# Mixing eight expert rows and the shared expert's row on TensorE, and filling the scan's chunk layout with copies inside SBUF

## What was changed

- TensorE takes all eight gated rows, and the shared output as a ninth product with the identity matrix: 18 products of 128x512 per tile where there were 10. The sum stays in PSUM, in four pairs of banks used in turn, and ScalarE and VectorE read it there. VectorE's three gated additions and its addition of the PSUM sum are gone.
- VectorE makes the diagonals of tiles 0 and 1 first, and those of tile n+2 behind the residual of tile n. `mix_mm` now counts twice per tile: after the fourth gated row and after the eighth. GpSimd waits for it in halves before it gathers into the buffers that tile n-2 used.
- Two tiles of the shared output, and behind layer 0 the four rows of the next norm, are loaded before the last expert rows are written; the other tiles of the shared output are loaded when the first tile's gathered rows are there.
- Each finished tile of the scan's input is copied from SBUF to SBUF into its 16 partitions of `HC`. The DRAM array `h1_d` is gone. `HC` and the scan's temporaries exchange places, and the second half of the gate weights no longer waits for the transposes out of `HC`.

```diff
--- before.py
+++ after.py
...
@@ -181,8 +180,8 @@
         OS = [work(4096, D), work(5120, D)]
         SUM = [work(n * D, D) for n in range(AT)]
         GB = [[RING[:, (8 * k + m) * D:(8 * k + m + 1) * D] for m in range(TOP_K)] for k in range(2)]
-        NROW = [RING[:, (16 + k) * D:(17 + k) * D] for k in range(4)]
-        DIAG = [[ROWS[:, k, m * P:(m + 1) * P] for m in range(MIX)] for k in range(2)]
+        NROW = [work(a, D) for a in (6144, 11296, 12320, 13568)]
+        DIAG = [[ROWS[:, k, m * P:(m + 1) * P] for m in range(TOP_K)] for k in range(2)]
         SG = [work(7168, FE), work(7424, FE)]
         UP = [ROWS[:, 2 + k, AT * P:AT * P + FE] for k in range(2)]
         GTE = ROWS[:, 2, 0:AT * N_EXP].rearrange("p (t e) -> p t e", t=AT)
...
@@ -266,15 +265,15 @@
...
         VST = ring[:, 0:(NCH + 1) * Q].rearrange("p (s q) -> p s q", q=Q)
-        HC = ring[:, 12416:12416 + L * D].rearrange("p (t n) -> p t n", t=L)
-        TEMP = ring[:, 20608:24576]
+        HC = ring[:, 16384:16384 + L * D].rearrange("p (t n) -> p t n", t=L)
+        TEMP = ring[:, 12416:16384]
         U = work(0, GROUPS * NCH).rearrange("p (g c) -> p g c", g=GROUPS)
         TZ = work(6144, GROUPS * P).rearrange("p (g n) -> p g n", g=GROUPS)
         KKS = work(14336, 8 * 240)[0:GI, :].rearrange("p (g n) -> p g n", g=8)
@@ -283,7 +282,7 @@
         WW = [tx[:, k * 1024:(k + 1) * 1024] for k in range(4)]
         WT = TEMP[:, 1024:2048].rearrange("p (k n) -> p k n", k=8)
         HG = [TEMP[:, 2560 + k * 512:3072 + k * 512] for k in range(2)]
-        HS = [work(6144 + n * D, D) for n in range(AT)]
+        HS = SUM
         CCF = [tx[:, k * 2304:(k + 1) * 2304].rearrange("p (d n) -> p d n", d=2) for k in range(2)]
         CC = [m.rearrange("p d (q j i) -> p d q j i", q=QB, i=GI) for m in CCF]
         BBF = [tx[:, 4608 + k * 256:4864 + k * 256].rearrange("p (d n) -> p d n", d=2) for k in range(2)]
...
@@ -417,33 +416,38 @@
             sp.wait_ge(S(g + "rows_free"), Z("rows_free") + 1)
             for k in range(2 if l == 0 else 1):
                 sp.dma_start(row(2 + k), mod_d[l, k:k + 1, 5 * D:6 * D].to_broadcast((P, D))).then_inc(S(g + "rows_in"), 16)
-            sp.wait_ge(S(g + "all_written"), Z("all_written") + 1)
             for k in range(2):
                 sp.wait_ge(S(g + f"so_out{k}"), Z(f"so_out{k}") + NT // 2 * 16)
-            for n in range(NT):
+
+            def shared_sum(n):
                 sp.dma_start(SUM[n], so_d[l][n * P:(n + 1) * P, :]).then_inc(S(g + f"so_in{n}"), 16)
 
+            for n in range(2):
+                shared_sum(n)
+            if l == 0:
+                for k, (q, r) in enumerate([(1, 0), (0, 0), (1, 1), (0, 1)]):
+                    sp.dma_start(NROW[k], mod_d[1, r:r + 1, q * D:(q + 1) * D].to_broadcast((P, D))).then_inc(S("s_rows"), 16)
+            sp.wait_ge(S(g + "all_written"), Z("all_written") + 1)
+            sp.wait_ge(S(g + "row_in0"), Z("row_in0") + 16 * TOP_K)
+            for n in range(2, NT):
+                shared_sum(n)
+
 
         def s5_sp(sp):
-            for k, (q, r) in enumerate([(1, 0), (0, 0), (1, 1), (0, 1)]):
-                sp.dma_start(NROW[k], mod_d[1, r:r + 1, q * D:(q + 1) * D].to_broadcast((P, D))).then_inc(S("s_rows"), 16)
-            for t in range(LT):
-                sp.wait_ge(S("m_x_ready"), CT + t + 1)
-                sp.dma_start(x2_d[t * P:(t + 1) * P, :], X[:, CT + t, :]).then_inc(S("s_x_out"), 16)
-            for t in range(AT):
-                sp.wait_ge(S("s_h_ready"), B("s_h_ready") + t + 1)
-                sp.dma_start(h1_d[t * P:(t + 1) * P, :], HS[t]).then_inc(S(f"s_h_out{t % 2}"), 16)
-            sp.wait_ge(S("s_x_out"), B("s_x_out") + 16 * LT)
-
             def load_w(n):
                 sp.dma_start(WW[n % 4], w_d[n]).then_inc(S(f"s_w_in{n % 4}"), 16)
 
-            for n in range(2):
-                load_w(n)
-            for k in range(2):
-                sp.wait_ge(S(f"s_h_out{k}"), B(f"s_h_out{k}") + AT // 2 * 16)
-            sp.dma_start(HC[0:LC, :, :], h1_d[N_CTX:N_ALL, :].rearrange("(c t) n -> c t n", t=L)).then_inc(S("s_hc_in"), 16)
-            sp.dma_start(HC[LC:NCH, :, :], h1_d[0:N_CTX, :].rearrange("(c t) n -> c t n", t=L)).then_inc(S("s_hc_in"), 16)
+            for t in range(AT):
+                if t >= CT:
+                    sp.wait_ge(S("m_x_ready"), t + 1)
+                    sp.dma_start(x2_d[(t - CT) * P:(t - CT + 1) * P, :], X[:, t, :]).then_inc(S("s_x_out"), 16)
+                sp.wait_ge(S("s_h_ready"), B("s_h_ready") + t + 1)
+                c = (t - CT if t >= CT else LT + t) * P // L
+                sp.dma_start(HC[c:c + P // L, :, :].rearrange("c t n -> c (t n)"), HS[t]).then_inc(S("s_hc_in"), 16)
+                if t == 1:
+                    for n in range(2):
+                        load_w(n)
+            sp.wait_ge(S("s_x_out"), B("s_x_out") + 16 * LT)
             for n in range(2, 4):
                 load_w(n)
             sp.dma_start(DROW, I["s5_d"].to_broadcast((P, D))).then_inc(S("s_d_in"), 16)
@@ -488,7 +492,6 @@
             xr = x2_d.rearrange("(c t) n -> t c n", t=L)
             for t in range(L):
                 sp.dma_start(X[(t % 2) * LC:(t % 2 + 1) * LC, t // 2, :], xr[t]).then_inc(S("s_xr_in"), 16)
-            sp.wait_ge(S("s_yt_tp"), B("s_yt_tp") + L)
             for w in range(2):
                 sp.dma_start(WG[1][:, :, w, :], wg[:, :, w, 1, :]).then_inc(S("s_wg_in1"), 16)
             sp.wait_ge(S("x3_ready"), B("x3_ready") + LT)
@@ -765,17 +768,21 @@
             for n in range(NT):
                 pe.wait_ge(S(g + "diag_ready"), Z("diag_ready") + n + 1)
                 pe.wait_ge(S(g + f"row_in{n % 2}"), Z(f"row_in{n % 2}") + 16 * TOP_K * (n // 2 + 1))
-                if n >= 2:
-                    pe.wait_ge(S(g + "sum_ready"), Z("sum_ready") + n - 1)
+                pe.wait_ge(S(g + f"so_in{n}"), Z(f"so_in{n}") + 16)
+                if n >= 4:
+                    pe.wait_ge(S(g + "x_ready"), Z("x_ready") + n - 3)
                 for half in range(2):
-                    for k in range(MIX):
-                        mm = nc.tensor.matmul(PS[:, 2 * (n % 2) + half, :], DIAG[n % 2][k], GB[n % 2][k][:, half * 512:(half + 1) * 512],
-                                              start=k == 0, stop=k == MIX - 1)
-                mm.then_inc(S(g + "mix_mm"), 1)
+                    nc.tensor.matmul(PS[:, 2 * (n % 4) + half, :], ident[:, :], SUM[n][:, half * 512:(half + 1) * 512], start=True, stop=False)
+                for k in range(TOP_K):
+                    for half in range(2):
+                        mm = nc.tensor.matmul(PS[:, 2 * (n % 4) + half, :], DIAG[n % 2][k], GB[n % 2][k][:, half * 512:(half + 1) * 512],
+                                              start=False, stop=k == TOP_K - 1)
+                    if k in (TOP_K // 2 - 1, TOP_K - 1):
+                        mm.then_inc(S(g + "mix_mm"), 1)
 
         def s5_pe(pe):
 
-            pe.wait_ge(S("s_hc_in"), B("s_hc_in") + 32)
+            pe.wait_ge(S("s_hc_in"), B("s_hc_in") + 16 * AT)
             for n in range(GROUPS // 4):
                 if n >= 4:
                     pe.wait_ge(S("s_u_ready"), B("s_u_ready") + n - 3)
@@ -1108,8 +1115,8 @@
                             body(i, False)
             output(1, act.snap(bodies * 2, min_val=1, max_val=2 * most), act.snap(bodies * 32, min_val=32, max_val=32 * most))
             for n in range(NT):
-                act.wait_ge(S(g + "sum_ready"), Z("sum_ready") + n + 1)
-                A(act.activation(junk[:, :], SUM[n], ACT.Square, accum_out=ss[:, n:n + 1]))
+                act.wait_ge(S(g + "mix_mm"), Z("mix_mm") + 2 * (n + 1))
+                A(act.activation(junk[:, :], bank2(2 * (n % 4)), ACT.Square, accum_out=ss[:, n:n + 1]))
                 act.activation(sd[:, n:n + 1], ss[:, n:n + 1], ACT.Sqrt, scale=1.0 / D, bias=eps[:, 0:1]).then_inc(S(g + "o_sd"), 1)
                 if l == 0 and n:
                     x_norm(n - 1)
...
@@ -1444,24 +1451,18 @@
             v.wait_ge(S(g + "all_written"), Z("all_written") + 1)
             v.wait_ge(S(g + "rows_in"), Z("rows_in") + (32 if l == 0 else 16))
 
-            def sums(n):
+            def gates(n):
                 if n >= 2:
-                    v.wait_ge(S(g + "mix_mm"), Z("mix_mm") + n - 1)
-                for k in range(MIX):
+                    v.wait_ge(S(g + "mix_mm"), Z("mix_mm") + 2 * (n - 1))
+                for k in range(TOP_K):
                     ins = v.tensor_scalar(DIAG[n % 2][k], ident[:, :], G8[:, n, k:k + 1], None, ALU.mult)
                 ins.then_inc(S(g + "diag_ready"), 1)
-                v.wait_ge(S(g + f"so_in{n}"), Z(f"so_in{n}") + 16)
-                v.wait_ge(S(g + f"row_in{n % 2}"), Z(f"row_in{n % 2}") + 16 * TOP_K * (n // 2 + 1))
-                for k in range(MIX, TOP_K):
-                    W(v.scalar_tensor_tensor(SUM[n], GB[n % 2][k], G8[:, n, k:k + 1], SUM[n], ALU.mult, ALU.add))
```

(35 more changed lines are left out.)

## The computation

```python
# moe_ffn, end: gates is (T, 8), dest says where an expert's output row lies
y = out[dest] * sw[:, None].astype(out.dtype)
routed = jax.ops.segment_sum(y, stok, num_segments=T)
return routed + swiglu(tok, sh_gate, sh_up, sh_down)
...
# reference, behind the mixture of layer i
x_ctx = x_ctx + mod_ctx[5] * rms_norm(f_ctx, norm_g[i, 3])
x_lat = x_lat + mod_lat[5] * rms_norm(f_lat, norm_g[i, 3])
...
# and ahead of the mixer of the next layer (here the scan)
h_lat = modulate(rms_norm(x_lat, norm_g[i, 0]), mod_lat[0], mod_lat[1])
h_ctx = modulate(rms_norm(x_ctx, norm_g[i, 0]), mod_ctx[0], mod_ctx[1])
```

## The kernel as it stood

| what | value |
|---|---|
| time, median of 3 runs | 3066.37 us (3063.06 to 3074.1) |
| the profiled execution's own time | 3072.05 us |
| its span in the profile | 3070.3 us |
| PE busy | 2507.1 us (82% of the span) |
| DVE busy | 979.6 us (32%) |
| ACT busy | 542.2 us (18%) |
| POOL busy | 1298.7 us (42%) |
| mean DMA rate | 262 GB/s |

### Profiler output for the unedited kernel

How to read it: one execution, slowest core, us unless ns; L and a number is a source line. 1 busy time by engine, 2 the same in 40 slices (tenths; PEclk the granted TensorE clock), 3 DMA queues, 4 the chain that set the end, 5 groups by cost and what they waited for, 6 DMA issues and landing times.

```text
span 3070.3 us, 35102 instructions
## 1 busy us (share of the span) xinstructions
PE 2507.1 (82%) x11363; PEld 1137.9 (37%) x11363; DVE 979.6 (32%) x2334; ACT 542.2 (18%) x911; POOL 1298.7 (42%) x1420
## 2 busy tenths in 40 slices
PE   5568889998899999999995637268688989998865
PEld 1034444445333333333332227263343333333322
DVE  4232333334222222222221537931351222222114
ACT  1021222222111111111110135110211111111110
POOL 0000989600266666666665400000014566665553
PEclk9789999999999999999997859688889999999987
DMA  9961962313778988898887755434149999999976
GB/s 339 386 216 60 364 250 90 119 51 156 291 266 319 369 301 323 322 324 337 280 300 263 250 157 171 128 122 129 52 182 368 412 406 348 358 407 389 370 295 223
DMA packets 265312, 805.67 MB, mean 262 GB/s; under 512 B 98223, under 2 KB 111151, under 8 KB 210863
## 3 DMA queue, kind: packets, MB, share of 16 engines
q0 software_dynamic: 145056, 553.88, 47.8%
q1 hardware_dynamic: 120188, 250.92, 23.2%
HBM read 987.55 MB, written 135.76 MB: 366 GB/s over the span
## 4 chain that ended last, share of the span: by engine, by line
PE 61%; DMA 19%; DVE 10%; issue 6%; POOL 1%; ACT 1%; SPq 0%; POOLq 0%; DVEq 0%; ACTq 0%
PE ps L733 20%; DMA sb_ring<-w_up,sb_widg 11%; PE ps L717 9%; PE ps L234 4%; DMA sb_ring<-ada_w 4%; PE ps L865 4%; PE ps L772 4%; PE ps L1017 3%; PE ps L949 2%; PE ps L906 2%; PE ps L987 2%; PE ps L986 2%; PE ps L992 1%; PE ps L682 1%; DVE sb_rows L336 1%
## 5 line engine op out<-in xcount | busy, mean ns | idle before, releaser
L733 PE MATMUL ps<-sb_ring,sb_work 128*64 128x512 f32 x3648 | 851.2, 621 | 100.5 <-DMA sb_ring<-w_up,sb_widg 96.1
L733 PEld LDWEIGHTS ps<-sb_ring,sb_work 128*64 128x64 f32 x3648 | 281.8, 143 | 655.3 <-issue 605.5
L717 PE MATMUL ps<-sb_ring,sb_work 128*64 128x512 f32 x1824 | 416.5, 598 | 2.1 <-DVE sb_work L1408 2.1
L1776 POOL TENSOR_TENSOR sb_work<-sb_work,sb_rows 128x256 f32<-128x256 f32 x10 | 7.7, 766 | 725.0 <-ACT sb_rows L1061 725.0
L1761 POOL DMA_INDIRECT sb_rows<-scratch_f,sb_idxg x118 | 118.4, 1004 | 403.6 <-DVE sb_idxg L1365 392.6
L1767 POOL DMA_INDIRECT sb_ring<-w_gate,sb_widg x228 | 236.2, 1036 | 73.2 <-issue 73.2
L1767 POOL DMA_INDIRECT sb_ring<-w_up,sb_widg x228 | 227.8, 999 | 69.5 <-issue 69.5
L1767 POOL DMA_INDIRECT sb_ring<-w_down,sb_widd x224 | 222.2, 992 | 68.2 <-issue 67.6
L1425 DVE TENSOR_TENSOR sb_work<-sb_work,ps 128x256 f32<-128x256 f32 x114 | 48.0, 421 | 565.1 <-ACT sb_work L1096 565.1
L717 PEld LDWEIGHTS ps<-sb_ring,sb_work 128*64 128x64 f32 x1824 | 120.8, 136 | 212.7 <-issue 199.1
L1373 DVE SCALAR_TENSOR_TENSOR sb_work<-sb_iota_b,sb_work 128x384 bf16<-128x384 bf16 (+1 forms) x236 | 134.0, 568 | 204.1 <-issue 184.5
(11 more groups left out here) (334 smaller groups left out, 3079.6 us busy)
## 6 DMA issues: line engine op xcount, KB each, us to landing
scratch_o<-sb_work POOLq DMA_DIRECT2D x228, 256.0 KB, 10.4
sb_ring<-ada_w SPq DMA_DIRECT2D x24, 2048.0 KB, 14.6
scratch_o<-sb_work SPq DMA_DIRECT2D x34, 1024.0 KB, 4.9
sb_x<-scratch_cc SPq DMA_DIRECT2D x16, 1152.0 KB, 5.3
scratch_w<-sb_x SPq DMA_DIRECT2D x32, 256.0 KB, 2.8
sb_ring<-w_gate SPq DMA_DIRECT2D x8, 1024.0 KB, 10.3
sb_ring<-w_up SPq DMA_DIRECT2D x8, 1024.0 KB, 12.4
sb_ring<-w_down SPq DMA_DIRECT2D x8, 1024.0 KB, 14.3
```

The lines of the kernel that those rows point to most:

```text
L717: mm = nc.tensor.matmul(PS[h * HB:(h + 1) * HB, 4 + half, :], HHT[u][:, j, h * HB:(h + 1) * HB], dn_rhs(2 * u + h, j, half), start=j == 0, ...
L733: mm = nc.tensor.matmul(PS[h * HB:(h + 1) * HB, 2 + u, :], XT[u][:, j, h * HB:(h + 1) * HB], gu_rhs(2 * u + h, j), start=j == 0, stop=j == ...
```

## Forecast, written ahead of the run

The bound was the chain through six tiles behind layer 0: products end near 1771 us, about 9 us of tail and 5 us of copy start the scan at about 1785 instead of 1820 us, 35 us saved. Predicted 3032 us, between 3018 and 3050.

## Timing with the edit

New time over old: 0.9943, so faster.

The changed kernel took 3057.34 us (median of 20 runs, 3036.45 to 3070.57). The kernel before took 3075.35 us (median of 20 runs, 3058.62 to 3095.55, its first three among them), 9 us more than the median of those three. The ratio is 0.9943, 95% interval 0.9925 to 0.9962: 17.5 us less, between 12 and 23 us. The changed kernel is faster, but by half of what was forecast, and the time lies above the range of 3018 to 3050 us.

A forecast was written before the change was run, and what follows sets the result against it.

The forecast's parts named there:

- The start of the first tile: Behind layer 0, the first tile's gathered rows land at about 1675 us instead of 1684.2, competing with 2 MB less of loads.
- six tiles' products in 96 us without a wait, and about 105 us with the tail: Mixing behind layer 0: six tiles' products take about 96 us, ending near 1771 us; the last tile's tail adds about 9 us.
- The price of a tile: Mixing: eighteen products per tile take about 15.9 us at the full clock; VectorE's remaining work, about 7 us, hides under them.
- a milder miss: Mixing: a gather that doesn't keep 16 us per tile of 4 MB, costing 10 to 15 us; no chance of its own.
- one copy at about 5 us: Hand-over to layer 0's scan: one copy inside SBUF, about 5 us, in place of a 6.0 us store and 17.7 us load.
- The end of the program: Behind layer 1: gathers some 4 us earlier, four tiles 66 instead of 59 us, tail 2 us less; sum zero, within 3 us.
- The rival with the lower clock level: TensorE stays at 1.2 GHz, ten tiles take about 32 instead of 16 us each, near 3190 us; slower overall given 0.03.
- The base: Whole kernel before the change: 3066.4 us, the median of three runs, from which the forecast subtracted its saving.

## Looking back

### Why the gain was half of the forecast

- **What the gain is made of.** The changed kernel is 0.57% faster, 17.5 us, and the main cause is two changes in the transfers, not the new sums. With the copies in place and the loads beside the gathers, the stretch from the last expert rows of layer 0 to the scan took 196.4 us with the new sums and 194.6 us with the old. First, only 1 MB of the shared output and the norm's rows are loaded before the last expert rows are written, and nothing else beside the first gathers, so the first product starts 20.9 us behind the last write instead of 30.9. With those loads put back beside the gathers it was 31.1 us. Second, all of the scan's chunks are in SBUF 10.0 us behind the last scan input instead of 24.3. With the old sums and only the copies, the stretch from the last expert rows to the scan fell from 208.4 to 194.6 us, and with the whole change to 184.5 us.
- **The start of the first tile came out right, in part by luck.** It was forecast about 9 us earlier, because 2 MB less of other loads would stand beside the first gathers. It came 10.0 us earlier, but the change takes 5 MB away: six loads of the shared output and four of the norm's rows, 512 KB each, were issued beside the gathers before, and none in the changed kernel.
- **The step that failed first: six tiles' products in 96 us without a wait, and about 105 us with the tail.** The price of a tile was right: eighteen products were forecast at 15.9 us and take 15.45 us at the full clock, and VectorE's 6.8 us hide under them. But in the kernel as changed the sixth tile's gathered rows came late. TensorE waited 3.57 us (6.75 us in a second trace of the same mixing), then was granted 0.55 of its clock in the next 6.8 us, and its first products and the rest of the tile took 18.7 instead of 15.45 us. The mixing took 111.2 us, as long as before (111.0). The forecast had a late gather as a milder miss, but looked for its cause in the gathers' own 4 MB per tile. The cause is the copies of the scan's input inside SBUF: with the scan's input sent through DRAM again and all else changed, there was no wait, the clock stayed at 1.00, the products took 95.2 us, and the mixing 104.8. With the copies kept, but 3 MB of tables and residuals moved out of the mixing, the wait was 1.67 us and the stretch 177.9 instead of 184.5 us.
- **The second term that was mis-sized: one copy at about 5 us.** It took 10.0 us. By itself, with empty queues, the same copy of 512 KB into 16 partitions lands after 6.6 us; a copy between 128 partitions takes 2.9 and the store to DRAM 2.6 us. The other 3.4 us are put down to its company, without a run that takes it apart: the fifth tile's copy and a residual's store were issued 2.7 and 2.1 us ahead of it in the same queues, and the first of four loads for the scan 5.2 us behind it. With the residual's store moved behind it, it took 8.5 us. The forecast's 5 us went by a store's 6.0 us, a transfer of another form.
- **Why 16 partitions are slow.** The Trainium skill, page "SBUF — State Buffer", section "Door 1: The DMA port swizzle", states that partitions 0 to 15 reach 4 of the 16 DMA ports of SBUF, with a limit of about 109 GB/s against 436 for 128 partitions. The Trainium skill, same page, section "The DMA setup-cost knee", gives a roughly fixed 2 us for every transfer. By these two, 512 KB would take an estimated 6.8 us into partitions 0 to 15 and 3.2 us into 128; the 6.6 and 2.9 us measured with empty queues agree within 0.3 us.
- **The two missed terms are the difference within the stretch.** 35 us were forecast there and 24 measured: 6 lost in the mixing, 5 in the copy. The halves don't add either: alone they saved 19.6 us (new sums, load order, and the scan's first tables loaded earlier) and 13.8 us (copies), together 33.4, and both at once 23.9. Beside the fast sums, the copies win 10.9 us at the end and lose 6.4 us on the way. By the second trace of the changed kernel's mixing, which took 114.4 instead of 111.2 us, they lose 9.6 us, so what they are worth there lies near 1.5 to 4.5 us.
- **The end of the program was right: nothing won, nothing lost.** Forecast were gathers 4 us earlier, four tiles 7 us longer and a tail 2 us shorter. The first product came 2.5 us earlier, the four tiles took 63.7 instead of 58.7 us, and what follows them 8.3 instead of 10.7 us. From the last write to the end it was 92.8 us after 92.6.
- **The rival with the lower clock level fell.** The forecast's way to a loss was that TensorE would hold the lower level of 1.2 GHz through the longer chain of products. Through the unbroken chain (1683.4 to 1758.8 us) the granted clock was 1.00; it was low only at the start of the first tile and behind the wait.
- **The base was too low.** The forecast subtracted from 3066.4 us, the median of three runs. Twenty runs, with these three among them, gave 3075.35 us, so 9 us of the miss in microseconds are not the change's.
- **What stays open.** The stretch saved 24 us in the traces, the whole kernel 12 to 23 us. Nothing behind the stretch gave it back, as forecast: from the scan's first operation to the last write of layer 1's expert rows it was 1115.8 us before and 1116.3 us after. Layer 0's expert loop took 823.0 us in the trace before and 830.5 after, but in five more kernels whose loop is the same it took 829.5, 830.1, 818.0, 826.0 and 829.3 us. The first of these five has the scan's input in DRAM and the second the old sums. The loop varies by 12 us without the change having touched it, and with one trace of the kernel before it can't be told whether it became a few microseconds longer.

### What to carry to other kernels

Price a transfer by a transfer of the same form: here 16 partitions in place of 128 changed both when 512 KB landed (6.6 instead of 2.9 us) and how long they occupied the DMA engines, which everything else then waits for. When an engine is made faster, ask what else will now be in the queues in the time that it leaves: here 18.3 us per tile had room for the copies, 15.45 us had not. And look at what stands beside the first transfer that a stage waits for; moving 5 MB of loads ahead of it or behind it brought 10 us.

### What the runs showed of the hardware that was not expected

512 KB from SBUF or DRAM into 16 partitions took 6.6 to 7.0 us from issue to landing, where 128 partitions took 2.9 and 3.5 us, and the copy inside SBUF held the 16 DMA engines 3.7 instead of 1.3 us each, on average. A wait of 3.57 us between products was followed by 6.8 us at a granted clock of 0.55, and the tile behind it took 18.7 instead of 15.45 us. Behind waits of 6.75 us in two other traces it took 17.7 and 17.4 us, so the longer wait did not cost more. A wait of 1.67 us cost only 0.24 us in the first products behind it.
